# Gated linear attention: first head's gates and memory samples in another order, outputs gated behind levels five and six, last gate rows in another place

## The diff under test

In head 0, TensorE makes the gate products of heads 1 to 3 at levels 0, 2, 4 (they were at 0, 3, 6), `sample_values` and `sample_keys` at levels 1 and 3 (2 and 5), and the four parts of `mem_samples` at levels 4 and 6, ahead of the turned keys, and at level 0 of head 1 (2, 4, 5, 6). ScalarE, VectorE and the waits follow that order. In heads 1 to 3, VectorE gates the outputs behind levels 4 and 5, counted from 0 (5 and 6), and updates the sample states ahead of the last `keep` instead of behind it; TensorE makes `sample_updates` at levels 5 and 6 (6 and 7). `g_rows3` takes the place of the ring buffers, so its load is issued early in head 2 instead of behind the last outputs; `o_tok3` lies over `v_tok`. The sample outputs of head 2 get a score bank.

```diff
...
         NTOT = SEQ - NBLK
         decay3 = at("decay3", [P, SEQ], O_X + 34880)
         ets = [at(f"totals{i}", [P, NTOT], o) for i, o in enumerate((O_C + 12608, O_X, O_X + 4064, O_X + 53312))]
-        g_rows = [at("g_rows", [P, 2, T], O_X + 20480), at("g_rows3", [P, 2, T], O_V)]
+        g_rows = [at("g_rows", [P, 2, T], O_X + 20480), at("g_rows3", [P, 2, T], O_H + 3 * ROW)]
         s_accs = [at(f"s_acc{i}", [P, NBLK, P], o) for i, o in enumerate((O_X + 38976, O_X + 12288, O_X + 16384, O_H + 5 * ROW + 5120))]
-        o_toks = [at("o_tok", [P, NBLK, DV], O_X + 43072), at("o_tok3", [P, NBLK, DV], O_H + 3 * ROW)]
+        o_toks = [at("o_tok", [P, NBLK, DV], O_X + 43072), at("o_tok3", [P, NBLK, DV], O_V)]
         k_tok = at("k_tok", [P, NBLK, P], O_X + 49216)
         st = at("st", [P, NBLK, DV], O_X + 57408)
         k_wide = at("k_wide", [P, H, 2, P], O_X + 43072)
...
         zt = at("zt", [P, T], O_X + 8128)
         gate_bufs = [(at("z_0", [P, T], O_H + 5 * ROW + 5120)[:], at("zt_0", [P, T], O_C + 12608)[:])] + [(z, zt[:]) for z in (ring[:, 0], ring[:, 1], at("z_3", [P, T], O_WS + 4096)[:])]
         cks = [at("ck_a", [P, 2, NB, MEM], O_X + 20480), at("ck_b", [P, 2, NB, MEM], O_H)]
-        cvs = [[at("cv_a0", [P, NB, MEM], O_X + 49216), at("cv_a1", [P, NB, MEM], O_WS + 8192)],
+        cvs = [[at("cv_a0", [P, NB, MEM], O_X + 49216), at("cv_a1", [P, NB, MEM], O_WS + 8224)],
                [at("cv_b0", [P, NB, MEM], O_H + 16384), at("cv_b1", [P, NB, MEM], O_H)]]
         q_blks = [at("q_blk_a", [P, 2, NB, 32], O_WS + 20480), at("q_blk_b", [P, 2, NB, 32], O_C + 4416)]
         p_blks = [at("p_blk_a", [P, 2, NB, 32], O_WS + 22528), at("p_blk_b", [P, 2, NB, 32], O_C + 8512)]
...
         TLO0 = DHI0 = 0
         s_dlo, DLO0 = s_su, 2 * H
         s_tst, TST0 = [s_gst, s_tst1], [16 * H, 0]
-        s_tl, TL0 = [s_sin, s_sout, s_spill[0], s_spill[1], s_gland, s_gsmp, s_tl6, s_tl7, s_tl8], [64, 64, 48, 48, 128, 16, 0, 0, 0]
+        s_tl, TL0 = [s_sin, s_sout, s_spill[0], s_spill[1], s_gland, s_gsmp, s_tl6, s_tl7, s_tl8], [64, 64, 48, 48, 96, 48, 0, 0, 0]
         s_hs, HS0 = s_x, 16
         s_fw, FW0 = [s_mem[0], s_mem[1], s_gate2, s_lvl], 16
         FWN = (JFF + 8, JFF + 8, JFF, JFF)
...
             before, part = GLA_USER[k - 4]
             return [(s_kt, 2 * before[1] + part + 1) if before[0] == "turn" else (s_cp, GLA_KEPT[before, part])]
 
+        def sample_bank(r):
+
+            return banks[0] if r == H - 1 else score_bank((H - 1, NLEV - 2), 1) if r == H - 2 else banks[7]
+
         def totals(hh, l):
 
             if l == 0:
...
             def gates_in(hh):
                 half = slice(HD * (hh % 2), HD * (hh % 2) + HD)
                 rows = g_rows[hh // 3]
-                sp.dma_start(rows[:, 0], g_spill[:, hh]).then_inc(s_gland, 16)
-                sp.dma_start(rows[half, 1], g_spill[half, 4 + hh // 2]).then_inc(s_gland, 16)
+                landed = s_gland if hh < H - 1 else s_gsmp
+                sp.dma_start(rows[:, 0], g_spill[:, hh]).then_inc(landed, 16)
+                sp.dma_start(rows[half, 1], g_spill[half, 4 + hh // 2]).then_inc(landed, 16)
 
             sp.wait_ge(s_wused, U_AIN + NA_IN)
             sp.dma_start(cks[0][:], cmk_d[0]).then_inc(s_cache, 16)
...
             sp.dma_start(st_ring[0][:], state_d[2]).then_inc(s_sin, 16)
             sp.wait_ge(s_y, 4)
             gates_in(2)
+            sp.wait_ge(s_mu, GLA_MULT[(2, 0), 1])
+            sp.wait_ge(s_as, H)
+            gates_in(3)
             sp.wait_ge(s_sn, 16)
             sp.dma_start(sstate_d[1], st_ring[1][:]).then_inc(s_sout, 16)
             sp.wait_ge(s_so, 2)
...
             sp.dma_start(st_ring[1][:], state_d[3]).then_inc(s_sin, 16)
             sp.wait_ge(s_sn, 24)
             sp.dma_start(sstate_d[2], st_ring[0][:]).then_inc(s_sout, 16)
-            sp.wait_ge(s_go, 2 * H)
-            gates_in(3)
             sp.wait_ge(s_sn, 32)
             sp.wait_ge(s_sout, 48)
             sp.dma_start(sstate_d[3], st_ring[1][:]).then_inc(s_sout, 16)
...
                     pe.wait_ge(s_kt, 2 * hh + 2)
                     pe.wait_ge(s_zb, 3 * H)
                     if hh == 0:
-                        pe.wait_ge(s_dpok, 1)
                         pe.wait_ge(s_sxk, SK_KEYS)
                     else:
                         pe.wait_ge(s_y, 2 * hh)
+                elif hh == 0:
+                    pe.wait_ge(s_dpok, 1)
                 if hh >= 1:
                     pe.wait_ge(s_sn, 8 * (hh - 1) + 4 * (half + 1))
                 for b in range(4 * half, 4 * half + 4):
-                    if b == 6 and hh >= 1:
+                    if b == 6 and 1 <= hh < H - 1:
                         pe.wait_ge(s_sst, 4 * hh)
                     pe.matmul(banks[4 + b // 2][:, (b % 2) * DV:(b % 2 + 1) * DV], k_tok[:, b], v_tok[:, b, hh * DV:(hh + 1) * DV],
                               start=True, stop=True).then_inc(s_kv, 1)
...
                 if r == H - 1:
                     pe.wait_ge(s_cp, len(GLA_KEPT))
                     pe.wait_ge(s_kt, 2 * H)
+                    pe.wait_ge(s_sst, 4 * (H - 1))
                 else:
                     pe.wait_ge(s_y, 2 * r + half + 1)
                 for j in range(2 * half, 2 * half + 2):
...
             def sample_outs(r):
                 pe.wait_ge(s_sn, 8 * (r + 1))
                 pe.wait_ge(s_prep, SP_QUERIES)
-                bk = banks[0 if r == H - 1 else 7]
+                if r == H - 2:
+                    pe.wait_ge(s_cp, GLA_KEPT[(H - 1, NLEV - 2), 1])
+                bk = sample_bank(r)
                 for m in range(2):
                     for j in range(4):
                         mm = pe.matmul(bk[32 * j:32 * j + 32, 0:DV], q_one[:, r, m, 32 * j:32 * j + 32], st_ring[r % 2][:, 4 * m + j],
...
                     if l < NLEV:
                         level_scores(hh, l)
                     else:
+                        if hh == 0:
+                            mem_samples(0, 2)
                         keys_turned(hh)
                     if hh == 0:
-                        if l in (0, 3, 6):
-                            gate_products({0: 1, 3: 2, 6: 3}[l])
-                        if l == 2:
+                        if l in (0, 2, 4):
+                            gate_products(l // 2 + 1)
+                        if l == 1:
                             sample_values()
-                        if l == 5:
+                        if l == 3:
                             sample_keys()
-                        if l in (2, 4, 5, 6):
-                            mem_samples(0, {2: 0, 4: 1, 5: 2, 6: 3}[l])
+                        if l in (4, 6):
+                            mem_samples(0, l // 2 - 2)
                     else:
+                        if (hh, l) == (1, 0):
+                            mem_samples(0, 3)
                         if l in (0, 1):
                             state_updates(hh - 1, l)
                         if l == 0 and hh >= 2:
...
                             outs(hh - 1, l - 2)
                         if l in (4, 5):
                             outs_turned(hh - 1, l - 4)
-                        if l in (6, 7):
-                            sample_updates(hh - 1, l - 6)
+                        if l in (5, 6):
+                            sample_updates(hh - 1, l - 5)
                     if l == 1 and hh + 1 < H:
                         diag_scores(hh + 1)
             sample_outs(H - 2)
...
 
                 if hh >= 1:
                     act.wait_ge(s_kv, NBLK * hh)
+                else:
+                    act.wait_ge(s_dpo, 1)
                 for b in range(2):
                     act.wait_ge(s_ss, scored(("turn", hh), b))
                     nc.scalar.activation(k_tok[:, 4 * b:4 * b + 4], score_bank(("turn", hh), b)[:].rearrange("p (j m) -> p j m", j=4), ACT.Copy).then_inc(s_kt, 1)
...
 
             def sample_kept(r):
 
-                out = banks[0 if r == H - 1 else 7][:, 0:DV]
+                out = sample_bank(r)[:, 0:DV]
                 act.wait_ge(s_so, r + 1)
                 nc.scalar.activation(o_junk[:], out, ACT.Square, accum_out=o_st[:, 0, r:r + 1]).then_inc(s_sst, 1)
                 act.wait_ge(s_sst, 4 * r + 1)
...
             for hh in range(H):
                 for l in range(NLEV + 1):
                     if hh == 0:
-                        if l in (0, 1):
-                            gates(1, l)
+                        if l == 0:
+                            gates(1, 0)
                         if l == 1:
+                            gates(1, 1)
                             gates(1, 2)
-                            sample_queries()
-                        if l in (3, 4, 5):
-                            gates(2, l - 3)
-                        if l in (6, 7):
-                            gates(3, l - 6)
-                        if l == 7:
-                            gates(3, 2)
-                        if l == 2:
                             act.wait_ge(s_sx, SX_VALUES)
```

(49 more changed lines are left out.)

## The program it belongs to

```python
def gla_chunked(q, k, v, log_a, h0):
    """S_t = diag(a_t) S_{t-1} + k_t^T v_t, o_t = q_t S_t"""
...
def mem_attend(mq, g_mq, mk, mv):
    q = rms_norm(mq.reshape(Bn, T, MEM_HEADS, HEAD_DIM), g_mq)
    s = jnp.einsum('bthd,bmhd->bhtm', q, mk) * ATTN_SCALE
    p = jax.nn.softmax(s, axis=-1)
    return jnp.einsum('bhtm,bmhd->bthd', p, mv).reshape(Bn, T, MEM_Q)
...
q, k, v, g, glr, mq = jnp.split(hn @ a_w_in[li], A_SPLITS, axis=-1)
log_a = jax.nn.log_sigmoid(glr @ a_w_gate2[li] + a_b_gate[li]) / GLA_TAU
o, h_T = gla_chunked(q * GLA_DK ** -0.5, k, v, log_a, gla_h0[li])
o = rms_norm(o, a_g_onorm[li]) * jax.nn.silu(g)
mem_o = mem_attend(mq, g_mem_q[li], mem_k[li], mem_v[li])
h = h + jnp.concatenate([o, mem_o], axis=-1) @ w_out
```

## Baseline

| | before |
|---|---|
| median of 3 runs (lowest to highest) | 2384.29 us (2383.07 to 2388.62) |
| profiled execution, its own time | 2384.32 us |
| span of the profiled execution | 2382.5 us |
| TensorE busy | 2325.0 us (98%) |
| VectorE busy | 1214.8 us (51%) |
| ScalarE busy | 764.1 us (32%) |
| GpSimd busy | 1213.5 us (51%) |

### Its profile

One profiled execution on the slowest core, in us unless ns is written; L12 is line 12 of the kernel. 1 busy time (PEld: TensorE's weight loads), 2 busy tenths in 40 slices (PEclk: granted clock), 3 DMA queues, 4 the chain that ended last, 5 costly groups with the idle time before them and its releaser, 6 DMA issues.

```text
span 2382.5 us, 46324 instructions
## 1 busy us (share of the span) xinstructions
PE 2325.0 (98%) x17693; PEld 2227.1 (93%) x17693; DVE 1214.8 (51%) x2275; ACT 764.1 (32%) x1574; POOL 1213.5 (51%) x885
## 2 busy tenths in 40 slices
PE   7999998989999999999999999999999999999999
PEld 6899997889999999999999888778999999999999
DVE  5422106862665655545556555614765555545555
ACT  5432115241433333321223444023443333331221
POOL 5222322014287777756676331300277777765663
PEclk9999997999999999999999999999999999999999
DMA  6111123232234344446643210510324444437642
GB/s 229 48 36 36 36 81 121 70 128 95 93 104 153 135 150 142 144 177 270 240 175 133 106 36 19 174 72 1 142 94 138 151 142 150 142 135 310 240 187 90
DMA packets 102465, 305.19 MB, mean 128 GB/s; under 512 B 9632, under 2 KB 25632, under 8 KB 99760
## 3 DMA queue, kind: packets, MB, share of 16 engines
q1 hardware_dynamic: 49104, 191.52, 22.6%
q10 hardware_dynamic: 53216, 111.67, 12.6%
HBM read 209.80 MB, written 93.36 MB: 127 GB/s over the span
## 4 chain that ended last, share of the span: by engine, by line
PE 88%; DVE 3%; issue 3%; POOL 2%; ACT 2%; DMA 1%; ACTq 0%; POOLq 0%; DVEq 0%; SPq 0%
PE bank L1386 11%; PE bank L1387 11%; PE bank L1388 11%; PE bank L955 8%; PE bank L957 7%; PE bank L956 7%; PE bank L1443 5%; PE bank L1445 5%; PE bank L1444 5%; PE bank L1163 2%; PE bank L1414 1%; PE bank L1413 1%; PE bank L1415 1%; PE bank L1666 1%; PE bank L1527 1%
## 5 line engine op out<-in xcount | busy, mean ns | idle before, releaser
L955 PE MATMUL bank<-x_hi,w_hi 128*128 128x344 f32 (+1 forms) x1160 | 383.0, 330 | 13.1 <-DVE x_lo L2440 5.4
L765 POOL TENSOR_TENSOR w_hi<-w_raw,zero 128x1024 fp32r<-128x1024 f32 x44 | 86.4, 1964 | 570.5 <-PE bank L957 460.4
L957 PE MATMUL bank<-x_hi,w_lo 128*128 128x344 f32 (+1 forms) x1160 | 370.4, 319 | 0.0
L956 PE MATMUL bank<-x_lo,w_hi 128*128 128x344 f32 (+1 forms) x1160 | 370.1, 319 | 0.0
L1386 PE MATMUL bank<-x_hi,f_hl 128*128 128x258 f32 x1280 | 362.0, 283 | 1.1 <-POOL f_hl L838 0.8
L1387 PE MATMUL bank<-x_lo,f_hl 128*128 128x258 f32 x1280 | 361.9, 283 | 0.0
L1388 PE MATMUL bank<-x_hi,f_hl 128*128 128x258 f32 x1280 | 361.3, 282 | 0.0
L1443 PE MATMUL bank<-t_in,g_hl 128*128 128x258 f32 x1008 | 285.1, 283 | 4.6 <-POOL g_hl L838 4.6
L1444 PE MATMUL bank<-t_in,g_hl 128*128 128x258 f32 x1008 | 284.6, 282 | 0.0
L1445 PE MATMUL bank<-t_in,g_hl 128*128 128x258 f32 x1008 | 284.4, 282 | 0.0
L838 POOL TENSOR_TENSOR f_hl<-f_raw,f_hl 128x512 fp32r<-128x512 f32 (+1 forms) x128 | 195.3, 1538 | 118.0 <-ACT f_hl L2059 43.8
(11 more groups left out here) (428 smaller groups left out, 5458.9 us busy)
## 6 DMA issues: line engine op xcount, KB each, us to landing
t_in<-hid_blocks SPq DMA_DIRECT2D x42, 1548.0 KB, 15.0
f_raw<-in_gu SPq DMA_DIRECT2D x88, 512.0 KB, 4.5
hid_blocks<-t_hi ACTq DMA_DIRECT2D x126, 258.0 KB, 3.7
w_raw<-in_w SPq DMA_DIRECT2D x55, 512.0 KB, 3.3
hid_blocks<-t_low ACTq DMA_DIRECT2D x72, 258.0 KB, 4.0
d_raw<-in_dn SPq DMA_DIRECT2D x24, 768.0 KB, 5.2
h<-h_ffn SPq DMA_DIRECT2D x4, 2064.0 KB, 15.5
hid_blocks<-hid_even_lo ACTq DMA_DIRECT2D x30, 258.0 KB, 6.0
```

What stands on the lines that cost most here:

```text
L765: nc.gpsimd.tensor_tensor(w_hi[:, s], w_raw[:, s], zero[:].broadcast_to([P, 1024]), ALU.add).then_inc(s_whi, 1)
L955: pe.matmul(out, wh, xh, start=(i == 0), stop=False)
L956: pe.matmul(out, wh, xl, start=False, stop=False)
L957: mm = pe.matmul(out, wl, xh, start=False, stop=(i == n - 1))
```

## Timing with the edit

The edit saved 0.57% of the run time.

| | before | after |
|---|---|---|
| median of 5 runs (lowest to highest) | 2383.09 us (2383.02 to 2388.62) | 2371.33 us (2367.30 to 2374.24) |
| ratio, 95% interval | | 0.9943 (0.9932 to 0.9954) |
| profiled execution, its own time | 2384.32 us | 2371.33 us |
| span | 2382.5 us | 2369.4 us |
| TensorE busy | 2325.0 us (98%) | 2322.4 us (98%) |

The change makes the kernel 11.8 us faster by the medians. The first rows of after are TensorE's timeline in head 0 (start, duration, engine, instruction); they answer to the earlier trace rows.

A forecast was written before the change was run, and what follows sets the result against it. The prediction took TensorE to bound the stage. Its terms, 12 (head 0) + 2 (heads 1 to 3) + 2 (first output product) + 1 (earlier sample states) = 17 us, took 2384.3 to 2367 us, range 2358 to 2377 us.

The forecast's parts named there:

- Head 0, forecast 12 us: Head 0: memory samples later, gates earlier; 4.5 us stall, about 2.5 of 3.2 us wait, about 5 us clock and VectorE waits.
- Heads 1 to 3, forecast 2 us: Heads 1 to 3: outputs gated a level earlier, so `sample_updates` stop waiting; 3.1 us less 1 us new waits, 2 us.
- The end of the stage, forecast 3 us: End of stage: head 3's gate rows load early, first output product gains about 2 us; earlier sample states add 1 us.
- The 1 us from earlier sample states: End of the stage: sample states updated earlier were to add 1 us.
- The way to a slower time: Head 0: memory samples' turns stall TensorE over 7.7 us before turned keys, clock stays down, near 2391 us; slower: 0.04.

## Review

### Why the time fell by less than forecast, and in another place

**The outcome.** The change took 11.8 us off 2383.1 us (ratio 0.9943, 0.9932 to 0.9954), and the cause is the order of heads 1 to 3: with VectorE gating the outputs, TensorE making the sample updates and VectorE updating the sample states where they had been, and all else changed, the kernel took 2382.55 us (0.9994, 0.9985 to 1.0004). Which of these three moves carries it was not tried apart. The new order of head 0 alone took 2384.02 us (1.0005, 0.9996 to 1.0015). In its trace head 0 was 5.3 us shorter up to the diagonal scores of head 2, and 4.4 us of them were lost again before the first output product: TensorE waited 4.2 us for the gated outputs instead of 3.1 us, and the granted clock was 0.50 at 432 to 440 us, behind one of these waits. So most of what head 0 won in that kernel was lost in the waits and the clock of heads 1 to 3.

**Head 0, forecast 12 us, measured 2.0 us: this step failed.** The forecast was that the stall of 4.5 us at the memory scores and the wait of 3.2 us at the state updates would go, and the low clock behind the stall with them. The waits did go. The clock did not stay up: the new order brings the gate products (16 rows) and the sample values (8 rows) close together, the granted clock falls there from 1.00 to 0.57 though TensorE is busy for 8.00 of 8 us, and level scores of 1.89 us take up to 3.68 us. The time that TensorE had stood still it now spends at the lower level (0.50, 1.2 GHz), and the first state updates start at 409.64 us instead of 409.75 us. Another 1.9 us are gained just behind, since without the wait these state updates run at full clock: the first eight take 1.55 us instead of 2.93 us.

What the forecast had wrong is the cause of the low clock, which it put down to the stall. With operands of 128 rows in these products, and no other change of order or size, the clock held to 384 us, the state updates started at 398.09 us, and the kernel took 2362.14 us. In the kernel before, the same operands brought the clock back to 1.00 from 384 to 400 us, behind a stall of 5.15 us, and the kernel took 2379.54 us; with 16 rows it fell in that place, from 0.89 at 384 to 387 us to 0.50 at 387 to 390 us, with TensorE busy throughout. The values differ with the rows in both kernels, which take these gates and sample values from other data; rows and values were not tried apart. From its first level scores to the state updates head 0 took 46.7 us before, 46.9 us changed, 42.8 us with 128 rows in the old order and 36.3 us with 128 rows in the new one. So with 128 rows the new order was worth 6.5 us there, not 12, and in the changed kernel the low clock took all of it.

The Trainium skill's page "TensorE: Matmul & The Clock Gate", section "The HAM clock gate", has the clock set "based on how busy the PE has been recently". The fall at the stall of the kernel before (1.00 at 368 to 376 us, 0.57 at 376 to 384 us) agrees with it; the fall in the changed kernel, out of a stretch without a wait, does not by the busy time that the profile shows, and there the measurement decides. In other kernels with the same order of head 0 the low stretch was shorter: head 0 took 43.3 us from its first level scores to the state updates both with head 0's order alone and with heads 1 to 3 put back, against 46.9 us in the changed kernel. What decides how long it lasts stays open.

**Heads 1 to 3, forecast 2 us, measured 5.3 us.** The mechanism was right: the sample updates no longer wait for the gated outputs (3.1 us in all, now none), and new waits of 0.76 and 0.21 us for the level operands stand against it, so the waits alone give the 2 us. What the forecast left out is the clock. Behind a wait of 1.25 us it was at 0.50 from 470 to 475 us, and the sample updates, level scores and state updates there took 3.4 us more than they take now (level scores 3.67 us instead of 1.90 us). Not every wait did this: behind one of 0.90 us at the end of head 1 the level scores took 2.00 us, as at full clock. With this part put back, the stage from the first level scores to the first output product took 157.4 us instead of 149.9 us.

**The end of the stage, forecast 3 us, measured 3.2 us.** The size held, and half of it by another way than forecast. From the sample outputs of head 2 to the first output product it is 18.08 us instead of 21.26 us. The wait of 2.0 us of the first output product is gone, as forecast; the early gate rows, whose load was issued at 463.56 us, at the end of head 2, instead of 513.12 us, make 1.3 us of that: loaded late again they made VectorE wait 2.8 us and the stage 1.3 us longer, while the time, 2372.07 us, cannot be told from 2371.33 us. The 1 us from earlier sample states was not found: TensorE still waits 1.57 us for them, where it waited 1.67 us. In its place sixteen state updates of head 3 took 2.87 us instead of 4.33 us, at the higher clock. That was luck in part, for with all but head 0's order the same wait of 1.57 us was followed by state updates of 3.82 us.

**Behind the stage, not forecast, 2.6 us.** From the first output product to the end the span shrank from 1859.4 to 1856.8 us with the same instructions. At 1560 to 1570 us the granted clock was 0.83 before and 1.00 after. With all but head 0's order the same stretch behind the stage took 1863.6 us, with a clock of 0.50 at 1550 to 1560 us, in a traced execution of 2379.05 us; this is why that kernel, whose stage was only 1.5 us longer than the changed one's, had a median of 2378.12 us as far as the trace shows. The parts of the change therefore add up in the stage (0.9 us for head 0's order alone and 8.6 us for the rest, against 10.1 us together) but not in the time. The clock changes between executions of one kernel: with the gate rows late again the traced execution took 2379.53 us, with 0.51 at 1550 to 1560 us and 0.987 over the whole, and the other four took 2370.24 to 2373.51 us, with 0.991 to 0.993 over the whole. So it is not shown that the change makes these 2.6 us. What decides whether the clock falls there was not tried and stays open.

**The sum.** 12 + 2 + 3 = 17 us were forecast, 2.0 + 5.3 + 3.2 + 2.6 = 13.1 us of the span were found. The forecast of 2367 us came near 2371.33 us by luck: two misses, 10 us too much in head 0 and 6 us too little elsewhere, went against each other. The way to a slower time, that the turns of the memory samples stall TensorE in front of the turned keys, hardly showed: there it waits 0.37 us.

### What to carry to other kernels

Where TensorE is the bound, a wait of a microsecond may cost more behind it than in it: look at the granted clock in the windows behind each wait, and price the wait with the work that then runs at the lower level. Before taking an order that fills a stall with small products, look at how many rows they contract: a busy TensorE need not be at its full clock. Compare variants stage by stage, between two instructions that both have, since the clock in a far stage may move the whole time by more than the part that is tested.

### What the runs showed of the hardware

The granted clock fell to its lower level while TensorE was busy without a gap, behind products that contract 16 and 8 rows (1.00 at 360 to 368 us, 0.57 at 368 to 376 us); with 128 rows, the same columns and the same count it was 1.00 in both. Not every such product was followed by a fall: behind six gate products of 16 rows at 364.92 us the clock of the kernel before stayed at 1.00 to 376 us, while in the kernel with all but head 0's order the same six, at 364.20 us, were followed by 0.73 at 368 to 376 us. The durations at full clock are the same for both: six gate products take 2.00 us with 16 rows and 1.95 us with 128.
